# Shift and scale weights in eight row blocks, and the head-column product behind the first query slab

**Trace summary.** One profiled execution on the slowest core, in us unless ns is written; L12 is line 12 of the kernel. 1 busy time (PEld: TensorE's weight loads), 2 busy tenths in 40 slices (PEclk: granted clock), 3 DMA queues, 4 the chain that ended last, 5 costly groups with the idle time before them and its releaser, 6 DMA issues.

```text
span 772.6 us, 12374 instructions
## 1 busy us (share of the span) xinstructions
PE 731.8 (95%) x4469; PEld 501.9 (65%) x4469; DVE 377.3 (49%) x959; ACT 290.5 (38%) x678; POOL 98.6 (13%) x169
## 2 busy tenths in 40 slices
PE   3899999999999989999999999999999999999986
PEld 3475687778785667888877888887634344434433
DVE  1364337777774087587999311112513244324423
ACT  3221157656774224668885001012522122212201
POOL 4331021122110113430110000000010000000000
PEclk9999999999999999999999999999999999999998
DMA  9996374969775621349999697467999999999991
GB/s 314 331 346 223 119 203 153 341 218 323 256 280 185 207 61 58 117 139 375 370 313 325 231 377 238 148 263 294 339 420 422 416 421 422 417 421 421 417 380 60
DMA packets 88650, 219.48 MB, mean 284 GB/s; under 512 B 11990, under 2 KB 55598, under 8 KB 75145
## 3 DMA queue, kind: packets, MB, share of 16 engines
q1 hardware_dynamic: 73360, 181.71, 64.3%
q0 software_dynamic: 7840, 31.67, 12.0%
q10 hardware_dynamic: 7384, 5.25, 2.2%
HBM read 207.07 MB, written 13.22 MB: 285 GB/s over the span
## 4 chain that ended last, share of the span: by engine, by line
PE 70%; DVE 8%; DMA 8%; ACT 6%; issue 4%; SPq 1%; ACTq 1%; POOLq 1%; POOL 0%; DVEq 0%
PE bank L1770 16%; PE bank L2103 13%; PE bank L2011 8%; PE bank L2128 6%; PE bank L2019 4%; PE bank L1680 3%; PE bank L1763 3%; PE bank L1993 3%; DMA conv_out<-in_w_mod 3%; DMA arena<-in_w_up 3%; PE bank L2155 2%; PE bank L1720 2%; DMA arena<-in_state_ssm 2%; DVE arena L1466 2%; DVE arena L1470 1%
## 5 line engine op out<-in xcount | busy, mean ns | idle before, releaser
L1770 PE MATMUL bank<-h_normed,weight_ring 128*128 128x264 f32 x1024 | 237.4, 388 | 1.7 <-ACT conv_work L1088 1.7
L1770 PEld LDWEIGHTS bank<-h_normed,weight_ring 128*128 128x128 f32 x1024 | 191.2, 190 | 36.9 <-issue 4.2
L2103 PE MATMUL bank<-arena,h_normed 128*64 128x512 f32 x136 | 60.3, 594 | 0.0
L2011 PE MATMUL bank<-y_T,weight_ring 128*128 128x264 f32 x256 | 59.0, 394 | 0.4 <-DVE y_T L1503 0.4
L2011 PEld LDWEIGHTS bank<-y_T,weight_ring 128*128 128x128 f32 x256 | 49.6, 195 | 9.2 <-issue 0.5
L1587 DVE TENSOR_TENSOR arena<-arena,bank 128x512 f32<-128x512 f32 x8 | 8.4, 1053 | 85.4 <-PE bank L2103 85.4
L1680 PE MATMUL bank<-identity,arena 128*128 128x128 f32 (+5 forms) x218 | 30.5, 280 | 13.7 <-ACT arena L904 9.3
L1080 ACT ACTIVATE arena<-conv_out,early_small 128x128 f32<-128x128 f32 x128 | 38.3, 387 | 10.8 <-DVE arena L1466 10.2
L2128 PE MATMUL bank<-arena 128*64 128x512 f32 x88 | 39.2, 595 | 0.0
L873 POOL DMA_INDIRECT h_normed<-h_scratch,token_rows x7 | 7.1, 1020 | 250.3 <-DVE token_rows L1554 135.1
L1390 DVE SCALAR_TENSOR_TENSOR conv_work<-conv_work,conv_out 128x288 f32<-128x288 f32 x72 | 37.6, 522 | 2.5
(11 more groups left out here) (403 smaller groups left out, 1224.2 us busy)
## 6 DMA issues: line engine op xcount, KB each, us to landing
weight_ring<-in_w_in SPq DMA_DIRECT2D x36, 1024.0 KB, 6.4
weight_ring<-in_w_mod SPq DMA_DIRECT2D x22, 1024.0 KB, 9.7
arena<-in_w_down SPq DMA_DIRECT2D x11, 1024.0 KB, 23.7
arena<-in_w_gate SPq DMA_DIRECT2D x10, 1024.0 KB, 13.7
weight_ring<-in_w_down SPq DMA_DIRECT2D x10, 1024.0 KB, 14.6
weight_ring<-in_w_up SPq DMA_DIRECT2D x9, 1024.0 KB, 24.9
arena<-in_state_ssm POOLq DMA_DIRECT2D x8, 1024.0 KB, 12.0
out_ssm_sample<-arena POOLq DMA_DIRECT2D x8, 1024.0 KB, 8.8
```

What stands on the lines that cost most here:

```text
L1770: ins = mm(ps[:, 0:T], w, hT[:, c, :], start=c == 0, stop=c == KD - 1)
L2011: ins = mm(ps[:, 0:T], w, yT[:, c, :], start=c == 0, stop=c == NXB - 1)
L2103: ins = mm(banks[i][BLK * e:BLK * e + BLK, :], xg[:, 4 * h + c, BLK * e:BLK * e + BLK], ws[e][c], start=h == 0 and c == 0, stop=h == 1 and ...
```

**Starting point.**

- time, median of 3 runs (lowest to highest): 774.99 us (773.93 to 775.7)
- span of the profiled execution: 772.6 us
- TensorE (PE) busy: 731.8 us, 95% of the span
- VectorE (DVE) busy: 377.3 us, 49%
- ScalarE (ACT) busy: 290.5 us, 38%
- data moved: 219.48 MB, mean 284 GB/s
- TensorE waits in the first 125 us: 9.3 us for the conditions, 3.2 for x_sample, 1.3, 1.0, 0.7, 0.5, 0.4 and 0.2 us for others

**Computes.**

```python
def layer(x, c, past, ssm0, conv0, w, w_router, b_router):   # 256 prompt tokens, then 8 samples
    mod = jax.nn.silu(c) @ w['w_mod'] + w['b_mod']            # w_mod: 1024 x 6144
    sh1, sc1, gt1, sh2, sc2, gt2 = [m[:, None, :] for m in jnp.split(mod, 6, axis=-1)]
    h = rms_norm(x, w['g_norm1']) * (1 + sc1) + sh1
    proj = h @ w['w_in']
    q, k, v, fl, z, xbc, dtr, ga, gb = split_cols(proj, IN_SIZES)
    q = rms_norm(q.reshape(b, l, N_HEADS, HEAD_DIM), w['g_q'])
    k = rms_norm(k.reshape(b, l, N_KV_HEADS, HEAD_DIM), w['g_k'])
    logf = jax.nn.log_sigmoid(fl + w['b_f'])                  # forget logits, 16 columns
    cf = jnp.cumsum(lf_all, axis=1)
    o_att = forgetting_attention(q, cf, qpos, k_all, v_all, cf)
    y_ssm, ssm_new, conv_new = mamba2_branch(z, xbc, dtr, ssm0, conv0, w)   # dtr: 32 columns
    m = sigmoid(ga) * (o_att @ w['w_pa']) + sigmoid(gb) * (y_ssm @ w['w_pb'])
    x = x + gt1 * (m @ w['w_o'])
    h2 = rms_norm(x, w['g_norm2']) * (1 + sc2) + sh2
    return x + gt2 * grouped_moe(h2, w_router, b_router, w['w_gate'], w['w_up'], w['w_down'])
```

**Change tried.** The shift and scale weights are loaded as eight blocks of 128 rows by 2048 columns (`cond`), runs of 8 KB. Four matmuls per block sum shift and scale side by side in one bank; `ma` is the first four blocks, `mb` the rest. A ring place is given free per block. x is multiplied with its inverse root mean square into h while the weights come, and gain and shift are applied in place in two halves (`mt` 0 and 1), lower blocks on ScalarE and upper ones on VectorE. The first key product takes the blocks of h as they come. The head-column product stands behind four key products and the first query product, its small weight loads behind the load of the first query slab, and the conv-state transposes behind two key products. The key norm follows the third query product where it followed the second.

```diff
+        condrow = u[:].rearrange("p c t -> p (c t)")[:, 8 * T:8 * T + 512]
...
-        jobs += [("vecs",), ("mod", 1), ("ssq", 0), ("modt", 1), ("mod", 0), ("modt", 0), ("cst", 0), ("cst", 1), ("fd",)]
-        jobs += [("k", i) for i in range(4)] + [("q", 0), ("ft",), ("q", 1), ("kn", 0), ("q", 2)]
-        jobs += [("kb", i) for i in range(4)] + [("q", 3), ("q", 4), ("qn", 0), ("q", 5)] + [("qb", i) for i in range(4)]
+        jobs += [("vecs",), ("ma",), ("ssq", 0), ("mb",), ("mt", 0), ("mt", 1), ("k", 0), ("k", 1), ("cst", 0), ("cst", 1)]
+        jobs += [("k", 2), ("k", 3), ("q", 0), ("fd",), ("q", 1), ("q", 2), ("kn", 0), ("q", 3)]
+        jobs += [("kb", i) for i in range(4)] + [("q", 4), ("ft",), ("qn", 0), ("q", 5)] + [("qb", i) for i in range(4)]
...
+        FIRST_BLOCKS, LAST_BLOCKS = range(4), range(4, KD)
+
         def slots_of(j):
             k = j[0]
+            if k in ("ma", "mb"):
+                return [("cond", c) for c in (FIRST_BLOCKS if k == "ma" else LAST_BLOCKS)]
...
-        side_home = {("mod", 2): NSLOT, ("mod", 3): NSLOT + 1}
+        side_home = {("cond", 6): NSLOT, ("cond", 7): NSLOT + 1}
...
-                if s == ("in", COL_K):
+                if s == ("in", SW):
...
-                if before[s]:
+                if before[s] and before[s][0] == "cond":
+                    sp.wait_ge(cond_used, before[s][1] + 1)
+                elif before[s]:
...
-                if s[0] == "mod":
+                if s[0] == "cond":
+                    sp.dma_start(dst, wmod[:, s[1]:s[1] + 1, 0:2 * D]).then_inc(slot_full[r], 16)
+                elif s[0] == "mod":
...
-            def shifted():
-
-                act.wait_ge(h_samples, 1)
-                for c in range(KD):
-                    act.wait_ge(hs_ready, c + 1)
-                    fn(hT[:, c, 0:NP], u[:, c, 0:NP], ACT.Identity, bias=modT[:, c, NS:NC]).then_inc(h_ready, 1)
...
+                elif k == "mb":
+                    ps = filled(act, ("ma",))
+                    fn(condrow[:, 0:256], ps[:, 0:256], ACT.Copy).then_inc(cond_rows, 1)
+                    release(act, fn(condrow[:, 256:512], ps[:, 256:512], ACT.Copy), ("ma",))
+                elif k == "mt":
+
+                    act.wait_ge(gsc_ready, j[1] + 1)
+                    for c in (2 * j[1], 2 * j[1] + 1):
+                        fn(hT[:, c, 0:NP], hT[:, c, 0:NP], ACT.Identity, scale=gsc[:, c, NS:NC], bias=modT[:, c, NS:NC])\
+                            .then_inc(h_low, 1)
...
-            def normed():
-
-                link(gain(8, 48))
-                for c in range(KD):
-                    v.scalar_tensor_tensor(u[:, c, 0:NP], xT[:, c, 0:NP], gsc[:, c, NS:NC], rs[:, 0, 0:NP],
-                                           ALU.mult, ALU.mult).then_inc(hs_ready, 1)
-                hs = hT[:, :, NP:T]
-                link(v.tensor_tensor(hs, xT[:, :, NP:T], gsc[:, :, 0:NS], ALU.mult))
-                link(v.tensor_tensor(hs, hs, rs[:, 0:1, NP:T].to_broadcast([128, KD, NS]), ALU.mult))
+            def modulated(h):
+
+                def both(x):
+                    return x.rearrange("p (x y) n -> p x y n", x=2)[:, :, 2 * h:2 * h + 2, :]
+
+                for x in range(2):
+                    ks = slice(4 * x + 2 * h, 4 * x + 2 * h + 2)
+                    ins = v.scalar_tensor_tensor(gsc[:, ks, :], modT[:, KD + ks.start:KD + ks.stop, :], 1.0,
+                                                 vec[:, 48 + ks.start:48 + ks.stop].unsqueeze(2).to_broadcast([128, 2, NC]),
+                                                 ALU.add, ALU.mult)
+                link(ins, gsc_ready)
+                hs = both(hT[:, :, NP:T])
+                link(v.tensor_tensor(hs, hs, both(gsc[:, :, 0:NS]), ALU.mult))
+                link(v.tensor_tensor(hs, hs, both(modT[:, 0:KD, 0:NS]), ALU.add))
+                for c in (4 + 2 * h, 5 + 2 * h):
+                    v.tensor_scalar(hT[:, c, 0:NP], hT[:, c, 0:NP], gsc[:, c, NS:NC], modT[:, c, NS:NC], ALU.mult, ALU.add)\
+                     .then_inc(h_high, 1)
...
-                    if j[1] == 1:
-                        normed()
-                    elif j[1] == 0:
-                        hs = hT[:, :, NP:T]
-                        link(v.tensor_tensor(hs, hs, modT[:, 0:KD, 0:NS], ALU.add), h_samples)
+                elif k == "mt":
+                    ps = filled(dve, j)
+                    for r in range(2):
+                        q = 2 * j[1] + r
+                        ins = v.tensor_tensor(modT[:, q:2 * KD:4, :],
+                                              ps[:, 128 * r:128 * r + 128].rearrange("p (i c) -> p i c", i=4)[:, :, 0:NC],
+                                              vec[:, q:2 * KD:4].unsqueeze(2).to_broadcast([128, 4, NC]), ALU.add)
+                        if r:
+                            release(dve, ins, j)
+                        else:
+                            link(ins)
+                    modulated(j[1])
...
                     read_out(dve, j)
+                    link(v.tensor_tensor(hT[:], xT[:], rs[:, 0:1, :].to_broadcast([128, KD, T]), ALU.mult))
...
+                elif k in ("ma", "mb"):
+                    read_out(pe, ("cT",))
+                    first = banks[bank_of[("ma",)][0]]
+                    for c in FIRST_BLOCKS if k == "ma" else LAST_BLOCKS:
+                        if c > 4:
+                            read_out(pe, ("xt", 2, 1))
+                            for _ in range(2):
+                                mm(sbank[:, 0:T], xT[:, 0, 0:128], xT[:, 1, :], start=True, stop=True)
+                        landed(("cond", c))
+                        for i in range(4):
+                            ins = mm(first[32 * i:32 * i + 32, :], cT[:, c, :], slot(("cond", c))[:, 0, 512 * i:512 * i + 512],
+                                     start=c == 0, stop=c == KD - 1, tile_position=(0, 32 * i))
+                        if c < NSLOT:
+                            ins.then_inc(cond_used, 1)
+                    if k == "mb":
+                        done(ins, ("ma",))
+                    continue
+                elif k == "mt":
+                    pe.wait_ge(cond_rows, 1)
+                    if j[1]:
+                        read_out(pe, ("ma",))
+                    for q in range(2):
+                        ins = flip(ps[:, 128 * q:128 * q + 128], condrow[:, 256 * j[1] + 128 * q:256 * j[1] + 128 * q + 128])
...
-                    read_out(pe, ("cT",))
                     for c in range(KD):
                         s = ("mod", 4 * j[1] + c // 2)
-                        if j[1] == 0 and c in (2, 4, 6):
-                            read_out(pe, ("xt", 2, 1))
-                            for _ in range((3, 3, 2)[c // 2 - 1]):
-                                mm(sbank[:, 0:T], xT[:, 0, 0:128], xT[:, 1, :], start=True, stop=True)
...
-                    pe.wait_ge(h_samples, 1)
                     for c in range(KD):
-                        pe.wait_ge(h_ready, c + 1)
...
+                    for c in (0, 4, 1, 5, 2, 6, 3, 7):
+                        if j == ("k", 0):
+                            pe.wait_ge(h_high, c % 4 + 1)
+                            if c < 4:
+                                pe.wait_ge(h_low, c + 1)
```

More of the change, by code:

```diff
@@ L296, in build @@
         late = [("yt", a, f) for f in range(2) for a in range(2)] + [("yt", 2, f) for f in range(2)]
-        NOBANK = {"ss", "sm", "ssm", "ys", "sc", "lg", "lgt", "zs"}
+        NOBANK = {"mb", "ss", "sm", "ssm", "ys", "sc", "lg", "lgt", "zs"}
         bank_of, at_bank = {}, [0] * NBANK
-        turned = 4
+        turned = 5
         for n, j in enumerate([j for j in jobs + late if j[0] not in NOBANK]):
             if j == ("bt", 0):
-                turned = 5
+                turned = 6
             b = (n + turned) % NBANK if j not in late else (5, 6, 4, 0, 1, 2)[late.index(j)]
@@ L373, in slot @@
                  u[:, 12:24, :].rearrange("p c t -> p (c t)")[:, 0:SLOT])
-            return home.rearrange("p (k n) -> p k n", k={"mod": 2, "wide": 4, "pa": 4}.get(s[0], KD))
+            return home.rearrange("p (k n) -> p k n", k={"cond": 1, "mod": 2, "wide": 4, "pa": 4}.get(s[0], KD))
         cond_in = sem("conditions_landed")
@@ L389, in build @@
         rd_ready = sem("x_rms_diagonals_ready")
-        hs_ready = sem("h_scaled")
-        h_ready = sem("h_prompt_block_ready")
-        h_samples = sem("h_samples_ready")
+        cond_used = sem("first_modulation_block_used")
+        cond_rows = sem("first_modulation_rows_copied")
+        h_low = sem("h_blocks_of_lower_half_ready")
+        h_high = sem("h_blocks_of_upper_half_ready")
         fd_exp = sem("head_exps_ready")
@@ L437, in build @@
         shq_in = sem("prompt_shift_landed")
-        sdiag_ready = sem("sample_rms_diagonal_ready")
         shdiff_rows = sem("shift_difference_rows_ready")
         shdiff_ready = sem("shift_differences_ready")
-        gsc_ready = sem("second_gain_ready")
+        gsc_ready = sem("gains_ready")
```

(11 more changed lines are left out.)

**Outcome.** Run time went up by 2.6%.

The changed kernel took 796.58 us where the kernel before took 774.55 us on the same chip: 1.0264 times as long, 95% interval 1.0242 to 1.0286. The prediction was 784.4 us with a range of 781.5 to 787.0.

What follows compares the result with a forecast made beforehand. The prediction took the modulation-weight stream to bound the kernel up to the first key product, with TensorE nearly always busy behind it. Sum: 775.0 - 0.5 + 9.9 = 784.4 us, 781.5 to 787.0 eight times in ten.

Steps and rivals of the forecast that it cites:

- The forecast for this stop: At the key norm, TensorE stands still behind VectorE's chain and key squares: 16.0 + 1.3 + 0.1 - 7.5 = 9.9 us.
- 0.5 us saved: Front: about 1 us from earlier last weight landing, some 0.3 us longer chain, conv-state transposes (0.66 us) into busy time.
- the 400 GB/s: Modulation weights at the start: pieces come at about 400 GB/s; the expert stage's 8 KB runs move 417 to 422.
- the sum: Whole kernel: 775.0 us, less 0.5 at the front, plus 9.9 of TensorE standing still, gives 784.4 us.
- One or two microseconds: After the long TensorE stop at the key norm: a lower granted clock could add one or two microseconds.
- no later stage would give anything back: Behind the key-norm stop: no later wait is long enough to take the delay back; weight loads and expert stage follow TensorE.

Runs made afterwards that it cites:

- the run meant to keep it up: Changed kernel with sixteen extra matmuls of 264 columns, whose results nobody reads, ahead of the key norm: 795.66 us in a single run.

**Why the prediction was wrong.**

**The main cause is the new order of jobs, and about half of its cost was foreseen.** The head-column product moved from ahead of the first key product to behind the first query product. VectorE needs 16.0 us of serial work after it and squares the keys for their norm only after that, so TensorE, with two query products between, stood still. The forecast for this stop was 9.9 us and the trace has 10.4; this step was right, mechanism and size. With the head-column product alone put back in front the stop was gone and the kernel took 789.79 us in place of 796.58. With the new order alone in the kernel before, and the weight loads in 4 KB runs as they had been, it took 792.97 us against 774.62: 18.4 of the 22.0 us lost, of which its trace shows 12.1 at the key norm, 4.0 at the query norm and 2.8 in two key products behind a stop of 1.5 us, at a granted clock of 0.50 from 35 to 40 us. The forecast missed by what stood beside the foreseen stop.

**The step that failed most: the start, put at "0.5 us saved".** Up to the end of the first two key products the change lost about 6.8 us, 5.1 of it ahead of the first product on h. The last 1 MB weight block did land a little earlier, at 5.1 + 24.4 = 29.5 us where it had landed at 31.2. (Its stream was not at the 400 GB/s that the prediction took for it: from 5 to 30 us all loads together moved 367 GB/s on average before and 380 after.) But x, the vectors and the conv states come through another queue at the same time, and they landed later: 5.0 us of waiting for x in place of 3.2, a new wait of 2.5 us for the convolution weights, and 19.4 us to land the conv states in place of 13.7. TensorE reached the blocks only at 22.7 us and worked through them without a pause until 36.2, so the earlier landing was worth nothing. The waits up to the first product on h rose from 15.0 to 19.3 us, the first four blocks' matmuls took 5.3 in place of 3.7 us (behind the stop of 2.5 us, at a granted clock of 0.68), the first two key products lost 1.7 us to the clock, and 0.9 us fewer filling matmuls were run: 4.3 + 1.7 + 1.7 - 0.9 = 6.8. With the head-column product in front, runs of 4 KB in place of 8 took the kernel from 789.79 to 783.65 us and the time to land the conv states from 19.5 to 12.1 us; in the traces the first product on h starts 3.7 us earlier for it. The 1.7 us of clock at the key products can't be laid to the loads: with the same loads and only the transposes of the head rows moved they were not lost, and with the old loads and the new order 2.8 us were. The Trainium skill (DMA: Bandwidth & Descriptors, section Queues, rings and completion order) says that a DMA engine serves its queues in turn, a whole packet at a time. By that rule, if a packet holds as many but longer pieces, the other queue's small loads are served later; the traces agree, with x in place at 15.7 us beside runs of 8 KB and at 12.3 beside 4 KB, but they show no single packets.

**A stop that the sum lacked: the query norm, 4.0 us.** The prediction had nothing for it. The change also puts the transposes of the head rows right ahead of the query norm. VectorE copies them before it squares the queries, and TensorE waited 2.4 us; a product behind it then took 5.2 us in place of 3.8, and the norm's own 0.2 more. This is the same kind of wait as the one foreseen, and the same reading of VectorE's order would have found it. With these transposes behind the norm the wait was 0.2 us and the product took 3.8 us.

**The clock was named and left out of the sum.** "One or two microseconds" stood beside the sum for a lower granted clock after the long stop; it was 1.7 us there (a query product 5.04 in place of 3.78, the key norm 1.11 in place of 0.69). But the clock was also low at three other places, after stops of only 1.7, 2.4 and 2.5 us (two key products, a query product, the first weight blocks), and those had not been thought of.

**The account.** 11.9 us at the key norm (10.4 + 1.7, less a wait of 0.2 that had been there), 4.0 at the query norm and 6.8 at the start are 22.7 us; the traces stand 22.0 apart where the key transposes begin, and 22.4 at the end. The forecast that no later stage would give anything back was right. With all three put back (head-column product in front, runs of 4 KB, head transposes behind the query norm) the kernel took 778.28 us against 775.53 before, 1.0026 times as long. What is left of the change, the row blocks and the earlier norm of x, brought no gain that shows.

**What stays open.** With the head-column product put back the time fell by 6.8 us although TensorE was 10.95 us earlier at the key transposes: 3.65 us went behind that point, with longer waits for ScalarE near 400 to 440 us. Moving only the transposes of the head rows gave such waits too and no gain in the time (795.82 us); with the head-column product in front and runs of 4 KB they were short again. The reason was not found. In three other kernels with the new blocks the first four blocks' matmuls took 5.0 to 5.9 us at a granted clock of 1.00, where the same number of columns had taken 3.66; so the clock is not the whole reason. Nor is it the wider matmuls alone, as one block took 1.07 us both with eight matmuls of 512 columns and with sixteen of 256 where the blocks came later. And the clock's part in the slow matmuls rests on its records in the same windows, as the run meant to keep it up let it fall.

**What to carry to other kernels.**

When a product moves behind other work, follow every engine that consumes it through its own order of jobs, and ask what the next product in line now waits for; here 17.3 us of VectorE work (16.0 and the squares) needed, by an estimate at 3.7 us each, about five products ahead of the key norm and got two. When a large stream gets longer runs, look at the small loads that share the time with it: the last landing of the stream may come earlier while the first things needed come later. Count each new stop of TensorE with the slower matmuls behind it.

**What the runs showed of the hardware.**

- Weight blocks in runs of 8 KB in place of 4 KB landed their last block at 29.5 us in place of 31.2 and kept 288 KB of another queue in flight for 19.4 us in place of 13.7. Between the two kernels that differ only in how these blocks are loaded the figures are 30.0 and 31.7 us, 19.5 and 12.1.
- The granted clock fell to its lower level, 1.2 of 2.4 GHz (0.50), after stops far shorter than the long one: behind a stop of 2.4 us a query product took 5.2 us in place of 3.8, at a mean of 0.72, and behind one of 1.7 us two key products took 9.0 us in place of 7.3, at a mean granted clock of 0.66 from 39 to 44 us. After a stop of the same 1.7 us, with only later transposes changed, they took 7.4, at 1.00, and with the new order alone, after 1.5 us, 10.2, at 0.50 from 35 to 40 us: after such short stops it fell in some traces and not in others.
- Behind a stop of 3.0 us that followed 7.4 us of steady matmuls the clock was 0.50 as well (80 to 82 us).
